# Recurrent layer: the order of GELU, tanh, first cross scores, memory values and first recurrence

## The edit

On ScalarE the four GELUs go from behind the key statistics to between the second and the third query square; the sigmoid table is loaded by hand; tanh of tiles 0 and 1 goes behind the sixth sigmoid and that of 2 and 3 behind the eighth; the first query and key (`prep`) go ahead of the four exponentials. On TensorE the second chunk of memory values goes behind the first head's scores by rows (`rest_r`). On VectorE its two evictions go behind the first head's maxima, and the first recurrence follows them; the other three move up by one head step. GpSimd's `mixed` follows, and so do the counts that the output projection waits for. The operations are the same, but for one more table load.

```diff
--- before.py
+++ after.py
@@ -822,6 +822,8 @@
                     mixed(m.vrow(hd), m.tile(hd))
 
                 prep(seq[0], 1)
+                if recurrence:
+                    mixed(slice(0, P), 0)
                 for g in range(n + 2):
                     if g in at:
                         prep(*at[g])
@@ -840,8 +842,8 @@
                             mixed(slice(0, P), 3 + j, up[:, j, :])
                     if g >= 2 and not cross:
                         finished(g)
-                    if recurrence and g < 4:
-                        mixed(slice(0, P), g)
+                    if recurrence and g < 3:
+                        mixed(slice(0, P), g + 1)
                 for m in seq:
                     bk.close(m.uses())
 
@@ -1101,8 +1103,8 @@
                         done(tile(claim(tt), s, 8 * j, KT, lambda k, half: memh[:, k, half, :]), tt)
                 pe.wait_ge(free[5], bk.emptied(5, gu - 1))
 
-            def mem_values(t0):
-                for c in range(2):
+            def mem_values(t0, cols=(0, 1)):
+                for c in cols:
                     s = chunk()
                     for mb in range(2):
                         tt = t0 + 2 * c + mb
@@ -1136,8 +1138,13 @@
                                     uch[:, j, 0, :], uch[:, j, 1, :], True, True), tt)
                 bk.close(EARLY_IN)
                 start(XA)
-                mem_values(24)
-                bk.close(late(USES_IN_R))
+                mem_values(24, (0,))
+                bk.close({b: n for b, n in late(USES_IN_R).items() if b not in (2, 3)})
+
+            def rest_r():
+
+                mem_values(24, (1,))
+                bk.close({b: USES_IN_R[b] for b in (2, 3)})
 
             def in_f():
 
@@ -1203,7 +1210,7 @@
                 pe.wait_ge(rs_ready, rsr.up())
                 spread_to(7, MLA.use(7, 0), 9, MLA.place)
 
-            def attention(seq, columns, s_pool=None):
+            def attention(seq, columns, s_pool=None, behind=None):
 
 
 
@@ -1318,6 +1325,8 @@
                 prep(seq[0], 1)
                 score_rows(*order[0], 0)
                 score_rows(*order[0], 1)
+                if behind:
+                    behind()
                 for g in range(n + 1):
                     if g + 1 < n:
                         score_rows(*order[g + 1], 0)
@@ -1413,12 +1422,12 @@
                 else:
                     if kind == "R":
                         in_r()
-                        attention((XA,), {"xa": lambda hd, j: rxv[:, j, hd * P:(hd + 1) * P]})
+                        attention((XA,), {"xa": lambda hd, j: rxv[:, j, hd * P:(hd + 1) * P]}, None, rest_r)
                     else:
                         in_f()
                         attention((FOX, XA_F), {"fox": lambda hd, j: vof[:, j, (hd // 2) * 192 + 64 * (hd % 2):][:, 0:P],
                                                 "xa": lambda hd, j: fxv[:, j, hd * P:(hd + 1) * P]})
-                    out_proj([1, 1, 2, 2, 0, 0, 1, 1] if kind == "R" else [2] * 4 + [1] * 4)
+                    out_proj([1, 1, 1, 2, 0, 1, 1, 1] if kind == "R" else [2] * 4 + [1] * 4)
                     for half in range(2):
                         repeat(pe, kept, HALF_B // 4, up_body(half == 0), (hr,))
                         repeat(pe, kept, KT // 2, down_body(1, HALF_B), (ar,))
@@ -1588,6 +1597,11 @@
                 for i in range(4):
                     sc.wait_ge(free[i], bk.emptied(i, 2))
                     square(i, full, rxq[:, i, :])
+                    if i == 1:
+
+                        for j in range(4):
+                            fn(rg[:, j, :], rg[:, j, :], ACT.Gelu_apprx_tanh).then_inc(gelu_ready, 1)
+                        exp_set()
                 stat(7, 1, full, M_MEM, 1.0 / D)
                 stat(6, 1, full, 2, 1.0 / D)
                 stat(4, 0, full, P, 1.0)
@@ -1595,9 +1609,14 @@
                     sc.wait_ge(free[i], bk.emptied(i, 3))
                     square(4 + i, full, rxk[:, i, :], M_MEM)
                 stat(5, 0, full, M_MEM // TB, 1.0)
-                for i in range(4):
-
-                    fn(rg[:, i, :], rg[:, i, :], ACT.Gelu_apprx_tanh).then_inc(gelu_ready, 1)
+                sc.preload_act_table(ACT.Sigmoid)
+
+                def decay(j):
+
+                    tt = 16 + 2 * j
+                    sc.wait_ge(free[tt % 4], bk.emptied(tt % 4, tt // 4))
+                    fn(rth[:, j, :], ra[:, j, :], ACT.Tanh, scale=csp[:, j:j + 1]).then_inc(act_step, 1)
+                    step.up()
 
                 for j in range(4):
 
@@ -1605,16 +1624,17 @@
                         tt = 16 + 2 * j + gate
                         sc.wait_ge(ready[tt % 4], bk.filled(tt % 4, tt // 4))
                         fn(dst[:, j, :], ps[tt % 4][:, :], ACT.Sigmoid, bias=col(bias, j)).then_inc(free[tt % 4], 1)
-                sc.wait_ge(free[2], bk.emptied(2, 5))
-                for j in range(4):
-                    fn(rth[:, j, :], ra[:, j, :], ACT.Tanh, scale=csp[:, j:j + 1]).then_inc(act_step, 1)
-                    step.up()
+                    if j == 2:
+                        decay(0)
+                        decay(1)
+                decay(2)
+                decay(3)
+                prep(XA, 0)
                 sc.wait_ge(act_step, step.at())
                 for j in range(4):
                     fn(ra[:, j, :], ra[:, j, :], ACT.Exp, scale=csn[:, j:j + 1]).then_inc(act_step, 1)
                     step.up()
                 sc.wait_ge(act_step, step.at())
-                prep(XA, 0)
                 for j in range(4):
                     fn(rth[:, j, :], rth[:, j, :], ACT.Sqrt).then_inc(sqrt_ready, 1)
                 exp_set()
@@ -2076,9 +2096,16 @@
                 head_stat(5, 0, M_MEM, 1, 64)
                 bk.close(EARLY_IN)
                 start(XA, 2)
-                for i in range(4):
+                for i in range(2):
                     mem_values(24, rxv, i)
-                bk.close(late(USES_IN_R))
+                bk.close({b: n for b, n in late(USES_IN_R).items() if b not in (2, 3)})
+
+            def rest_r():
+
+                for i in range(2, 4):
+                    mem_values(24, rxv, i)
+                bk.close({b: USES_IN_R[b] for b in (2, 3)})
+                recurrence(0)
 
             def recurrence(i):
 
@@ -2269,6 +2296,8 @@
                 if seq[0].name == "swa":
 
                     head_stat(5, -1, T, 1)
+                if layers[l] == "R":
+                    rest_r()
                 for g in range(n + 2):
                     if g + 1 < n:
                         maxima(*order[g + 1], 0)
@@ -2290,8 +2319,8 @@
                         maxima(*order[g + 1], 1)
                     if seq[0].name == "swa" and g < 2:
                         pooled(l, g)
-                    if layers[l] == "R" and g < 4:
-                        recurrence(g)
+                    if layers[l] == "R" and g < 3:
+                        recurrence(g + 1)
                 for m in seq:
                     bk.close(m.uses())
 
```

## What the kernel has to compute

```python
def rglru_group(h, w_in, conv_w, conv_b, w_r, b_r, w_i, b_i, lam):
    u, gate, xq = jnp.split(h @ w_in, [D_LRU, 2 * D_LRU], axis=-1)
    u = causal_conv4(u, conv_w) + conv_b
    ub = u.reshape(B, S, LRU_BLOCKS, LRU_BLK)
    r = jax.nn.sigmoid(jnp.einsum("bsnc,ncd->bsnd", ub, w_r).reshape(B, S, D_LRU) + b_r)
    i = jax.nn.sigmoid(jnp.einsum("bsnc,ncd->bsnd", ub, w_i).reshape(B, S, D_LRU) + b_i)
    log_a = -LRU_C * r * jax.nn.softplus(-lam)
    a = jnp.exp(log_a)
    b = jnp.sqrt(-jnp.expm1(2.0 * log_a)) * (i * u)
    _, hs = lax.associative_scan(_lin_combine, (a, b), axis=1)
    y = hs * jax.nn.gelu(gate, approximate=True)
    return y, xq

def memory_group(xq, mem, g_mem, w_kv, q_gain, k_gain):
    kv = rms_norm_2(mem, g_mem) @ w_kv
    k, v = jnp.split(kv, [XA_WIDTH], axis=-1)
    q = rms_norm_2(xq.reshape(B, S, XA_HEADS, XA_HD), q_gain)
    k = rms_norm_2(k.reshape(B, M, XA_HEADS, XA_HD), k_gain)
    v = v.reshape(B, M, XA_HEADS, XA_HD)
    s = jnp.einsum("bshd,bmhd->bhsm", q, k) * (1.0 / math.sqrt(XA_HD))
    return jnp.einsum("bhsm,bmhd->bshd", jax.nn.softmax(s, axis=-1), v)

# the layer: x = x + concat([y, cross]) @ w_out, then the squared-relu MLP
```

## Where the time went without the edit

| | |
|---|---|
| time, median of 3 | 2413.42 us (2413.34 to 2413.59) |
| profiled execution | 2409.47 us, span 2407.7 us |
| TensorE matmul busy | 2302.4 us (96%) |
| VectorE, ScalarE, GpSimd busy | 1029.9 (43%), 498.7 (21%), 1669.4 us (69%) |
| mean granted TensorE clock | 0.988 |

### One profiled run, no edit

How to read it: one execution, slowest core, us unless ns; L and a number is a source line. 1 busy time by engine, 2 the same in 40 slices (tenths; PEclk the granted TensorE clock), 3 DMA queues, 4 the chain that set the end, 5 groups by cost and what they waited for, 6 DMA issues and landing times.

```text
span 2407.7 us, 29684 instructions
## 1 busy us (share of the span) xinstructions
PE 2302.4 (96%) x11024; PEld 1882.1 (78%) x11024; DVE 1029.9 (43%) x1302; ACT 498.7 (21%) x955; POOL 1669.4 (69%) x1378
## 2 busy tenths in 40 slices
PE   6989999999998999999998699999999899999999
PEld 4777888888777788888887478888878777888887
DVE  7674433322466443332256646125344344540430
ACT  3254211110126311111014321001111163100100
POOL 5567777777656767776777777667766567776774
PEclk9999999999999999999999899999999999999999
DMA  4201222222320122222332023222222200222222
GB/s 165 104 18 36 88 105 87 99 85 96 114 93 19 36 104 87 105 82 97 101 119 94 33 87 105 90 103 88 104 105 88 88 36 36 88 105 87 105 88 87
DMA packets 37892, 207.93 MB, mean 86 GB/s; under 512 B 3580, under 2 KB 10364, under 8 KB 16936
## 3 DMA queue, kind: packets, MB, share of 16 engines
q1 hardware_dynamic: 37800, 206.70, 24.4%
HBM read 204.55 MB, written 2.13 MB: 86 GB/s over the span
## 4 chain that ended last, share of the span: by engine, by line
PE 85%; POOL 6%; DVE 4%; ACT 2%; issue 2%; DMA 0%; DVEq 0%; POOLq 0%; SPq 0%; ACTq 0%
PE ps L909 26%; PE ps L914 26%; PE ps L913 26%; POOL wl L706 2%; PE ps L1291 1%; POOL win L751 1%; PE ps L1262 1%; POOL act L791 1%; POOL wh L701 1%; PE ps L1181 0%; PE ps L989 0%; DVE h L1825 0%; PE ps L1220 0%; DVE t L1825 0%; PE ps L1266 0%
## 5 line engine op out<-in xcount | busy, mean ns | idle before, releaser
L706 POOL TENSOR_TENSOR wl<-raw,wh 128x512 fp32r<-128x512 f32 (+1 forms) x776 | 1031.4, 1359 | 0.2
L701 POOL TENSOR_SCALAR wh<-raw 128x1024 fp32r<-128x1024 f32 (+1 forms) x388 | 427.4, 1121 | 581.6 <-PE ps L909 457.7
L909 PE MATMUL ps<-h,wh 128*128 128x512 f32 x1576 | 617.9, 392 | 26.8 <-DVE h L1825 19.2
L914 PE MATMUL ps<-h,wl 128*128 128x512 f32 x1576 | 613.9, 390 | 0.0
L913 PE MATMUL ps<-h,wh 128*128 128x512 f32 x1576 | 613.8, 389 | 0.0
L909 PE MATMUL ps<-act,wh 128*128 128x512 f32 x1120 | 438.2, 391 | 2.8 <-POOL act L791 1.8
L913 PE MATMUL ps<-act,wh 128*128 128x512 f32 x1120 | 436.2, 390 | 0.0
L914 PE MATMUL ps<-act,wl 128*128 128x512 f32 x1120 | 436.2, 389 | 0.0
L909 PEld LDWEIGHTS ps<-h,wh 128*128 128x128 f32 x1576 | 296.1, 188 | 95.7 <-issue 28.6
L914 PEld LDWEIGHTS ps<-h,wl 128*128 128x128 f32 x1576 | 296.1, 188 | 62.1
L913 PEld LDWEIGHTS ps<-h,wh 128*128 128x128 f32 x1576 | 296.3, 188 | 61.4 <-issue 1.0
(11 more groups left out here) (341 smaller groups left out, 2633.3 us busy)
## 6 DMA issues: line engine op xcount, KB each, us to landing
raw<-w_gu SPq DMA_DIRECT2D x44, 1024.0 KB, 4.8
raw<-w_up SPq DMA_DIRECT2D x32, 1024.0 KB, 4.8
raw<-w_down_b SPq DMA_DIRECT2D x32, 1024.0 KB, 4.9
raw<-w_down_a SPq DMA_DIRECT2D x32, 704.0 KB, 4.0
raw<-w_in_a SPq DMA_DIRECT2D x14, 1024.0 KB, 4.9
raw<-w_in_f SPq DMA_DIRECT2D x13, 1024.0 KB, 4.9
raw<-w_in_r SPq DMA_DIRECT2D x11, 1024.0 KB, 4.9
raw<-w_out_a SPq DMA_DIRECT2D x8, 1024.0 KB, 8.2
```

What stands on the lines that cost most here:

```text
L701: pool.tensor_scalar(hi_s[:, part], raw[s][:, part], 1.0, 1.0, ALU.mult, ALU.mult).then_inc(hi_done, 1)
L706: return pool.tensor_tensor(lo_s[:, part], raw[s][:, part], hi_s[:, part].bitcast(F32), ALU.subtract)
L909: first = pe.matmul(out, w_hi, v_hi, start=start, stop=False)
L914: return pe.matmul(out, w_lo, v_hi, start=False, stop=stop)
```

## Timing with the edit

The edit hardly moved the run time (-0.39%).

| | before | after |
|---|---|---|
| time, median of 5 | 2413.42 us (2410.97 to 2416.58) | 2402.40 us (2400.74 to 2406.20) |
| profiled execution, span | 2409.47 us, 2407.7 us | 2406.20 us, 2404.4 us |
| ratio, 95% interval | | 0.9961 (0.995 to 0.9972) |

The kernel is faster by 0.39% in the ratio (9.4 us of 2413.42), by 11.0 us between the medians. The profiled executions lie only 3.3 us apart.

The account below looks back on a forecast made before the run. The prediction took TensorE (96% busy) to bound the kernel, but other engines to order the recurrent layer from gates to projection. 4.9 + 1.0 = 5.9 us, taken as 5.7, gave 2407.7 us, range 2404.3 to 2411.8.

Parts of the forecast that it names:

- the first term: From gates to the last head's sum on GpSimd: that sum ends near 1369.7 instead of 1374.57, 4.9 us gained.
- the second: At the output projection: TensorE's 1.0 us wait for the last mixed tile goes.
- Step 1: ScalarE ahead of the first sigmoid: GELUs between query squares bring gates about 3.5 us, last value chunk about 4 us earlier.
- Step 2: VectorE, recurrent layer: the first recurrence begins near 1325 instead of 1336.27, as first scores and maxima hide behind the last value chunk.
- Step 3: VectorE: a third recurrence, about 9 us, ahead of the first head's output leaves 2 of 11 us; GpSimd returns 2 to 3.
- Step 4: Output projection: the 1.0 us wait for the last mixed tile goes, as one mixed tile now lies ahead of the sum.
- The rival: Recurrent layer: early recurrence holds back all heads, recurrences take 8 to 9 us, last sum 3 us later: 2416.4 us; slower 0.06.

## Review

### Why the prediction was wrong

Measured was 2402.40 us, forecast 2407.7 with a range of 2404.3 to 2411.8. The direction was right; the gain of 5.7 us is about half of the 11.0 us between the medians.

**The step that failed.** The forecast added up 4.9 us for the earlier last sum and 1.0 us for the last mixed tile, and took 5.7 of their sum. Both terms were read off one profile of the kernel before, in which the first head's scores ran at full clock, and the price of those scores at half clock stood at nothing. In two further profiles of the same kernel they ran at half clock, and the layer was 2.3 and 2.4 us longer. Against these two the first term measured 7.4 to 9.0 us and the second 0.8 to 2.0. In sum: 5.7 us forecast, 1.3 to 1.8 us more in the layer even against the profile that was used (547.0 to 540.0 and 539.5), 2.3 to 2.4 us for the slow scores. That makes 9.3 to 9.9 us. The other 1.1 to 1.7 us of the 11.0 can't be placed: the unchanged layers differ between executions by more than that.

**What the change is worth, and where.** In the recurrent layer, from its first gate eviction to the next layer's first, the kernel before took 547.0, 549.3 and 549.4 us in three profiles, and with the change 540.0 and 539.5 us in two. Against the two slower ones, which lie nearer to the medians, that is 9.3 to 9.9 us, which agrees with the 9.4 us of the ratio 0.9961. Two causes share it about evenly: TensorE's wait for the gate sigmoids, which fell from 4.0 us to 0.8 and 0.5 as the GELUs left ScalarE's path, and its wait of 2.8 us for the second head's key, which is gone as the first scores hide behind the second value chunk. With the GELUs alone put back the layer took 544.2 us, 4.2 to 4.7 more than with the change; with the GELUs moved alone it took 544.4 us, 4.9 to 5.0 less than the slower profiles before. The rest, 5.1 to 5.2 us (549.3 and 549.4 less 544.2), comes from everything but the GELUs. The recurrences have no visible share in it: with them alone put back behind the maxima the layer took 540.0 us and the whole 2401.41 us, against 540.0, 539.5 and 2401.88 with all of the change. So it lies with the tanh between the sigmoids, the first query ahead of the exponentials and the scores between the value chunks. Two runs that differ in just these three agree: the layer took 544.4 us with the GELUs moved alone and 540.0 with the whole change but the recurrences, 4.4 us less. The three were not run apart, and that the lost wait for the second head's key is what they are worth is read from the traces and not shown by a run of its own.

**Step 1, the GELUs off ScalarE's path: right.** Forecast were 3.5 us at the first sigmoid and 4 us at the last value chunk. With the GELUs moved alone it was 3.5 us (62.6 to 59.1 us in the layer) and 4.2 us (82.8 to 78.6). In the change's first profile the sigmoid gained only 2.0 us, as the matmuls of the memory keys ahead of it ran at half clock for part of their time (0.41 us instead of 0.28); in its second one it gained 3.6. The Trainium skill, on the page "ScalarE: Activation LUTs", section "What ACT_TABLE_LOAD costs", adds a drain of about 1.38 us to the 1.28 us of each switch to another table set. The trace doesn't agree: in the kernel before, the load before the GELUs starts at 1303.71 and the first GELU at 1305.00, 1.29 us later, and what was gained is 1.28 + 2.19 us and not 1.4 more.

**Step 2, the first recurrence near 1325 us: right in place, wrong in what it was measured against.** In the change's second profile, where the layer begins 0.3 us later than in the first one before, it starts at 1325.25. But the forecast took 1336.27 us, from the one profile at hand, as the start before. In the other two profiles of the same kernel it starts 2.4 to 2.5 us later in the layer, as the first head's scores run at half clock and VectorE waits 2.87 us for the second head's scores instead of 0.82. With the change the first recurrence starts 0.5 us behind the last value eviction in both profiles, whatever the clock does to those scores, since it stands ahead of the maxima that need them. But it isn't this order that wins the 2.4 us for the layer. With the recurrences alone put back behind those maxima, the first one still started at 83.4 us and the layer took 540.0: the wait of 2.8 us ahead of the scores was gone, and they ran at 0.39 us a matmul. So the early scores and keys are enough for this gain. It was invisible in the profile that the sum was made from, while the sum was taken off the median of 2413.42 us and not off the profile's own 2409.47. The table of time and profile before held both numbers, 3.95 us apart, a hint that the profiled execution had met less of something than the timed ones; 2.3 to 2.4 us of it stand at this place.

**Step 3, one more recurrence ahead of the first head's output leaves 2 us: right against the profile that was used.** The output comes at 104.0 and 102.5 us in the layer, against 106.6 there and 109.0 in the slower two. GpSimd's split of the low halves of a weight chunk took 5.37 us instead of 6.70, shorter as forecast. But the 6.70 us had run mostly beside the fourth recurrence, which starts at 1362.86, and not beside the third, as the forecast had it. The last sum started at 122.4 and 120.8 us instead of 127.4: 5.0 and 6.6 us, where 4.9 was forecast, and 7.4 and 9.0 us before the 129.8 of the slower two.

**Step 4, 1.0 us more at the last mixed tile: too small.** From the last sum to the projection's first eviction the kernel before took 15.7 us in all three profiles, the change 13.7 and 14.9. So 0.8 to 2.0 us were won there. In the first profiles the wait went from 1.0 us to 0.6, and the clock adds to it: the projection's first matmuls took 0.63 us before and 0.39 after. In the change's second profile the wait is gone, but four of those matmuls took 0.63 us again, and 0.8 us are left. How much of the 2.0 us is the order and how much the clock stays open.

**The rival, recurrences that hold the heads back so that the last sum ends 3 us later: half right.** They do hold them back: with the recurrences put back the first head's output came 2.9 to 4.4 us earlier and the last sum 0.4 to 2.0 us earlier. But the projection then waits for the tiles of the later recurrences, and the layer's end is the same. So the early first recurrence neither carried the gain nor cost 3 us.

**The range.** With the slow scores of step 2 in it, the same sum gives 5.9 + 2.4 = 8.3 us, so 2405.1 us, and a range as wide around it (2401.7 to 2409.2) would have held the result. The spread that was left out can be seen in the unchanged layers: the two layers ahead took 1245.7 to 1250.1 us in eight profiles, the last one 611.6 to 615.4.

### What to carry to other kernels

A gain that is summed up from one profile is the gain against that execution. If its time lies below the median by about as much as the effect one looks for (3.95 us here, for a forecast of 5.7), the chain must be read for places where TensorE's clock decides how long another engine waits: at such a place a typical execution can be slower than the trace. Work that is moved so that TensorE's wait ahead of it goes, as the first scores between two dense chunks of matmuls, can gain what the place costs at half clock and not only at full. And an earlier start on one engine is worth only what the last consumer sees: 3.1 to 4.4 us earlier for the first recurrence came to nothing at the layer's end.

### What the runs showed of the hardware

The granted clock of TensorE falls from 2.4 to 1.2 GHz for some us at places that differ between executions of one program: three profiles of the kernel before ran the first head's scores once at 0.39 us a matmul and twice at 0.63, behind a wait of 2.8 us in all three. The Trainium skill says on the page "TensorE: Matmul & The Clock Gate", Part 1, that the number of slow matmuls at a kernel's start varies between runs of the same kernel. These traces show the same in the middle of a kernel, and the price when such matmuls stand in a chain across engines: 2.3 us of the layer.

Behind the wait of 4.0 us for the sigmoids the gates ran at 0.63 us a matmul, in all three profiles before as with the GELUs put back; with waits of 0.5 to 0.8 us there (the change twice, the recurrences put back, the GELUs moved alone) no half clock was seen at that place.

A split of a weight chunk on GpSimd took 2.07 us for its high halves and 5.02 us for its low ones beside a VectorE that was idle for most of the time, and 3.40 and 6.70 us beside the recurrences (kernel before):

```profile
1315.41 2.07 POOL L701 TENSOR_SCALAR wh<-raw 128x1024 fp32r<-128x1024 f32 x2 [4.87 <-issue]
1317.44 5.02 POOL L706 TENSOR_TENSOR wl<-raw,wh 128x512 fp32r<-128x512 f32 x4
...
1357.96 3.40 POOL L701 TENSOR_SCALAR wh<-raw 128x1024 fp32r<-128x1024 f32 x2
1361.33 6.70 POOL L706 TENSOR_TENSOR wl<-raw,wh 128x512 fp32r<-128x512 f32 x4
```
